# Router on unnormalised rows, gains folded into its weights, and a top-2 selection by all pairs

**Trace summary.** The page is one execution under the profiler, slowest core; times in us unless marked ns, Lnnn a source line. Parts: engine busy times, 40 slices in busy tenths (PEclk is TensorE's granted clock), DMA queues, the critical chain, the costliest instruction groups (busy, mean ns, idle before and its releaser), DMA issues.

```text
span 1306.1 us, 29798 instructions
## 1 busy us (share of the span) xinstructions
PE 1259.7 (96%) x13320; PEld 737.3 (56%) x13320; DVE 366.1 (28%) x485; ACT 246.3 (19%) x328; POOL 22.4 (2%) x37
## 2 busy tenths in 40 slices
PE   9999999999999999999999999999799999999775
PEld 6998888888989833453433643453243453354222
DVE  4776644444666520011010111011011101001102
ACT  5644544423573200000000000000000000000001
POOL 2000000000100000000000000000000000000000
PEclk9999999999999999999999999999999999999998
DMA  9843755423855989999999999999999999999995
GB/s 314 297 149 112 268 177 178 175 73 122 284 197 214 368 329 407 408 355 408 409 408 409 408 408 408 408 408 408 409 408 408 408 400 409 402 407 408 403 407 214
DMA packets 132070, 430.76 MB, mean 330 GB/s; under 512 B 12375, under 2 KB 18807, under 8 KB 131810
## 3 DMA queue, kind: packets, MB, share of 16 engines
q1 hardware_dynamic: 130354, 423.49, 83.7%
q0 software_dynamic: 1584, 5.33, 1.1%
HBM read 427.71 MB, written 2.11 MB: 329 GB/s over the span
## 4 chain that ended last, share of the span: by engine, by line
PE 86%; DMA 11%; DVE 1%; ACT 1%; SPq 0%; issue 0%; POOL 0%; POOLq 0%; DVEq 0%
PE psum L1871 34%; PE psum L1891 17%; PE psum L1392 9%; PE psum L1394 9%; PE psum L1393 9%; DMA ring<-in_moe_w 8%; DMA ring<-in_moe_w_end 2%; PE psum L1608 1%; PE psum L1845 1%; PE psum L1928 1%; PE psum L1820 1%; PE psum L1411 1%; PE psum L1744 0%; PE psum L1567 0%; SPq L503 0%
## 5 line engine op out<-in xcount | busy, mean ns | idle before, releaser
L1871 PE MATMUL psum<-ring,xe 128*32 128x512 f32 (+1 forms) x5376 | 519.7, 541 | 20.7 <-DMA ring<-in_moe_w 15.7
L1871 PEld LDWEIGHTS psum<-ring,xe 128*32 128x32 f32 x5376 | 168.9, 110 | 351.5 <-issue 270.8
L1891 PE MATMUL psum<-ring,gT 128*32 128x256 f32 x4640 | 260.6, 381 | 10.5 <-DMA ring<-in_moe_w 10.5
L1891 PEld LDWEIGHTS psum<-ring,gT 128*32 128x32 f32 x4640 | 147.9, 110 | 126.7 <-issue 19.1
L1253 DVE TENSOR_TENSOR gate<-gate,psum 128x768 f32<-128x768 f32 (+3 forms) x32 | 24.5, 766 | 527.5 <-ACT gate L819 527.5
L911 DVE TENSOR_TENSOR wlo<-raw,whi 128x2048 fp32r<-128x2048 f32 (+1 forms) x66 | 145.3, 2227 | 58.4 <-ACT whi L649 58.1
L819 ACT ACTIVATE gate<-psum 128x768 f32<-128x768 f32 (+3 forms) x32 | 21.1, 661 | 614.7 <-PE psum L1871 614.7
L649 ACT CAST whi<-raw 128x2048 fp32r<-128x2048 f32 (+1 forms) x66 | 120.2, 1862 | 56.5 <-PE psum L1394 32.5
L1392 PE MATMUL psum<-whi,f_hi 128*128 128x512 f32 (+1 forms) x320 | 123.8, 387 | 1.1 <-DVE wlo L911 0.9
L1394 PE MATMUL psum<-whi,f_lo 128*128 128x512 f32 (+1 forms) x320 | 121.4, 379 | 0.0
L1393 PE MATMUL psum<-wlo,f_hi 128*128 128x512 f32 (+1 forms) x320 | 121.3, 379 | 0.0
(11 more groups left out here) (238 smaller groups left out, 807.7 us busy)
## 6 DMA issues: line engine op xcount, KB each, us to landing
ring<-in_moe_w SPq DMA_DIRECT2D x608, 512.0 KB, 13.8
raw<-in_ffn_w SPq DMA_DIRECT2D x33, 1024.0 KB, 5.5
ring<-in_moe_w_end SPq DMA_DIRECT2D x64, 512.0 KB, 14.7
raw<-in_w_mix_in SPq DMA_DIRECT2D x21, 1024.0 KB, 7.1
raw<-in_w_mix_out SPq DMA_DIRECT2D x8, 1024.0 KB, 5.2
raw<-in_w_mix_in SPq DMA_DIRECT2D x4, 544.0 KB, 6.0
x<-in_x SPq DMA_DIRECT2D x2, 512.0 KB, 4.3
raw<-in_w_mix_in SPq DMA_DIRECT2D x2, 512.0 KB, 6.4
```

What stands on the lines that cost most here:

```text
L1871: ins = mm(banks(j, n)[o:o + 32, g, 0:2 * q].rearrange("p (i b c) -> p i b c", i=2, c=64), rows_[:, k * CAP + 32 * g:k * CAP + 32 * (g + 1 ...
L1891: ins = mm(bank[bk][32 * q:32 * (q + 1), at_:at_ + 256], gT[j % 2][:, a:a + 32], w[:, o:o + 256], start=j == 0 and n == 0 and at_ == 0, st ...
```

**Old kernel.**

| what | before |
|---|---|
| median of three runs | 1306.81 us (1305.81 to 1308.97) |
| profiled execution, its own time | 1308.07 us |
| its span in the profile | 1306.1 us |
| mean granted TensorE clock | 0.994 |
| PE, PEld busy | 1259.7 us (96%), 737.3 us (56%) |
| DVE, ACT, POOL busy | 366.1 us, 246.3 us, 22.4 us |
| bytes moved, mean rate | 430.76 MB, 330 GB/s |

**Computes.**

```python
def rmsnorm(x, g):
    xf = x.astype(jnp.float32)
    y = xf * lax.rsqrt(jnp.mean(xf * xf, axis=-1, keepdims=True) + EPS)
    return (y * g.astype(jnp.float32)).astype(x.dtype)
...
def moe_swiglu(h, w_router, w1, w3, w2):
    """Top-2-of-8 SwiGLU experts, softmax over the selected logits (Mixtral routing)."""
    logits = jnp.einsum('bsd,de->bse', h, w_router).astype(jnp.float32)
    top_val, top_idx = lax.top_k(logits, TOP_K)
    top_w = jax.nn.softmax(top_val, axis=-1)
    gates = jnp.sum(jax.nn.one_hot(top_idx, N_EXPERTS, dtype=jnp.float32) * top_w[..., None], axis=-2)
    out = jnp.zeros_like(h)
    for e in range(N_EXPERTS):
        out = out + gates[..., e:e + 1].astype(h.dtype) * swiglu(h, w1[e], w3[e], w2[e])
    return out
...
def reference(x, w_mix_in, w_mix_out, g_mix, rel_bias, gla_w_gate, gla_b_gate, gla_g_norm, conv_w,
              g_ffn, ffn_w1, ffn_w3, ffn_w2, moe_router, moe_w1, moe_w3, moe_w2, g_final):
...
    for layer in range(DEPTH):
        h = rmsnorm(x, g_mix[layer])
        u = h @ w_mix_in[layer]
...
        mixed = jnp.concatenate([att, go, cv], axis=-1)
        x = x + mixed @ w_mix_out[layer]

        h = rmsnorm(x, g_ffn[layer])
        if layer % 2 == 0:
            i = layer // 2
            f = swiglu(h, ffn_w1[i], ffn_w3[i], ffn_w2[i])
        else:
            i = layer // 2
            f = moe_swiglu(h, moe_router[i], moe_w1[i], moe_w3[i], moe_w2[i])
        x = x + f
    return rmsnorm(x, g_final)
```

**Modification.** The router's logits are formed from the rows as they stand after the residual. The gains of the second layer's second norm, a new input `g_cols`, are multiplied into the router's weights in the setup. The root of the mean square is a positive factor common to all logits of a row: it doesn't enter the selection, and is multiplied into the difference of the two highest logits (`gdiff`) and into the rows that the experts read, `xn_hi` and `xn_lo`. `h` of this norm now holds the rows times the gains, without the root. The squares of tile 0 are written to PSUM, those of tile 1 too, after tile 1's transposes have been read.

The selection takes all 64 differences of a row's logits at once, compares them with a threshold that breaks ties by index (`ties`), and adds up for each expert how many stand above it; fewer than 1.5 means chosen, fewer than 0.5 means highest. The separate columns of highest, second, and gate difference come after the first gather's selection matrix. Filler matmuls: of the eight-step loops' fillers three and, after the logits, four of ten remain. In the setup the splits of blocks 3 to 5 change places with the router's. Left out below are the signature, the new semaphore `router_scaled` and the table of small tiles' other lines.

```diff
--- before.py
+++ after.py
@@ -268,8 +268,8 @@
         conv_k = small[:, 72:84]
         gnorm = small[:, 84:86]
         logit = small[:, 88:104]
-        hot1, hot2, key, second = small[:, 104:120], small[:, 120:136], small[:, 136:152], small[:, 152:168]
-        m1, m2, r1, r2 = small[:, 168:170], small[:, 170:172], small[:, 172:174], small[:, 174:176]
+        g_cols = small[:, 184:192]
+        hot1, hot2, place_of, by_sign = small[:, 104:120], small[:, 120:136], small[:, 136:152], small[:, 152:168]
         gdiff, gexp, g1, g2 = small[:, 176:178], small[:, 178:180], small[:, 180:182], small[:, 182:184]
         chosen = nc.alloc_sbuf_tensor_at("chosen", [P, 16], F32R, offset=router_at + 256)
         router_parts = router[:].rearrange("p (k i e) -> p k i e", k=KD, i=2)
@@ -594,6 +595,7 @@
             pool.dma_start(gnorm, gla_g_norm).then_inc(params_loaded, 16)
             pool.dma_start(setup_router[:].rearrange("p (k e) -> p k e", k=KD),
                            moe_router[0].rearrange("(k p) e -> p k e", p=P)).then_inc(params_loaded, 16)
+            pool.dma_start(g_cols, g_cols_in).then_inc(params_loaded, 16)
             pool.wait_ge(ones_set, 3)
             gate_weights(0)
             pool.wait_ge(bias_sb, 1)
@@ -650,7 +652,8 @@
 
             def norm_squares(i, t):
                 act.wait_ge(x_ready, 2 * (i - 1) + t + 1) if i else act.wait_ge(x_loaded[t], 16)
-                nc.scalar.activation(h[:, t * D:(t + 1) * D], x[:, t * D:(t + 1) * D], ACT.Square,
+                to = h[:, t * D:(t + 1) * D] if i != 3 else psum[:, 512 * (0 if t else 6):512 * (2 if t else 8)]
+                nc.scalar.activation(to, x[:, t * D:(t + 1) * D], ACT.Square,
                                      accum_out=sq[:, t:t + 1]).then_inc(squares, 1)
                 act.wait_ge(squares, 2 * i + t + 1)
                 nc.scalar.activation(ms[:, t:t + 1], sq[:, t:t + 1], ACT.Copy, scale=1.0 / D, bias=EPS).then_inc(means, 1)
@@ -768,10 +771,13 @@
                     split(b + 19)
                 norm_squares(2 * l + 1, 0)
                 turn_hi(2 * l + 1, 0)
-                norm_squares(2 * l + 1, 1)
                 if l == 0:
+                    norm_squares(2 * l + 1, 1)
                     split(b + 20)
                 turn_hi(2 * l + 1, 1)
+                if l:
+                    act.wait_ge(hT_ready, 14)
+                    norm_squares(2 * l + 1, 1)
 
 
             def d_silu(c, t, turn=0, width=FC):
@@ -864,10 +870,10 @@
             nc.scalar.copy(setup_bias[0:NH, :], bank[4][0:NH, :]).then_inc(bias_sb, 1)
             split(1)
             split(2)
-            act.wait_ge(params_loaded, 64)
-            nc.scalar.copy(router_parts[:, :, 0, :], router_whole).then_inc(router_split, 1)
             for k in range(3, 6):
                 split(k)
+            act.wait_ge(router_scaled, 1)
+            nc.scalar.copy(router_parts[:, :, 0, :], router_whole).then_inc(router_split, 1)
             mixer(0)
             dense_chunk(0)
             dense_chunk(1)
@@ -878,7 +884,10 @@
             mixer(1)
             act.wait_ge(logit_ps, 1)
             for t in range(NT):
-                nc.scalar.copy(xn_hi[:, t * D:(t + 1) * D], h[:, t * D:(t + 1) * D]).then_inc(xn_h, 1)
+                act.wait_ge(roots, 6 + t + 1)
+                act.wait_ge(h_ready, 6 + t + 1)
+                nc.scalar.activation(xn_hi[:, t * D:(t + 1) * D], h[:, t * D:(t + 1) * D], ACT.Copy,
+                                     scale=rs[:, t:t + 1]).then_inc(xn_h, 1)
             act.wait_ge(gdiff_sb, 1)
             nc.scalar.activation(gexp, gdiff, ACT.Exp).then_inc(gexp_sb, 1)
             sweep_experts(0)
@@ -935,6 +944,21 @@
             def norm(i, t):
                 norm_row(i, t)
                 turn_lo(i, t)
+
+            def ties():
+
+                square = [P, EXPERTS, EXPERTS]
+                first = gate[1][:, 0:EXPERTS * EXPERTS].rearrange("p (a b) -> p a b", a=EXPERTS)
+                number = consts[:, K_IOTA:K_IOTA + EXPERTS]
+                link(nc.vector.tensor_tensor(first, number.rearrange("p (a b) -> p a b", a=1).broadcast_to(square),
+                                             number.rearrange("p (a b) -> p a b", b=1).broadcast_to(square), ALU.is_lt))
+                nc.vector.tensor_scalar(first, first, -float(np.finfo(np.float32).tiny), None, ALU.mult)
+
+            def gains_row(t):
+
+                dve.wait_ge(gains_loaded, 16 * 3)
+                nc.vector.tensor_tensor(h[:, t * D:(t + 1) * D], x[:, t * D:(t + 1) * D], g_row[:],
+                                        ALU.mult).then_inc(h_ready, 1)
 
             def ones_row(l):
 
@@ -1091,7 +1115,14 @@
                     ins.then_inc(x_ready, 1)
                     if t and l == 0:
                         split(b + 20)
-                    norm(2 * l + 1, t)
+                    if l == 0:
+                        norm(2 * l + 1, t)
+                    else:
+                        dve.wait_ge(x_ready, 4 + t + 1)
+                        gains_row(t)
+                        if t == 0:
+                            ties()
+                        turn_lo(2 * l + 1, t)
 
 
             def d_mult(c, t, turn=0, width=FC):
@@ -1165,30 +1196,20 @@
 
             def route():
                 dve.wait_ge(logit_ps, 1)
-                parts = bank[4][:, 0:64].rearrange("p (t i e) -> p t i e", t=NT, i=4)
-                link(nc.vector.tensor_copy(second.rearrange("p (t e) -> p t e", t=NT), parts[:, :, 1, :]))
-                link(nc.vector.tensor_tensor(logit.rearrange("p (t e) -> p t e", t=NT),
-                                             second.rearrange("p (t e) -> p t e", t=NT), parts[:, :, 0, :], ALU.add))
-                down = consts[:, K_DOWN:K_DOWN + EXPERTS]
-                for src, m, r, hot in ((logit, m1, r1, hot1), (second, m2, r2, hot2)):
-                    if src is second:
-                        link(nc.vector.scalar_tensor_tensor(second, hot1, -3.0e38, logit, ALU.mult, ALU.add))
-                    link(nc.vector.tensor_reduce(m, src.rearrange("p (t e) -> p t e", t=NT), AX, ALU.max))
-                    for t in range(NT):
-                        o = EXPERTS * t
-                        ins = nc.vector.scalar_tensor_tensor(key[:, o:o + EXPERTS], src[:, o:o + EXPERTS], m[:, t:t + 1],
-                                                             down, ALU.is_equal, ALU.mult)
-                        if t == 0:
-                            ins.then_inc(dve_step, 1)
-                            step[0] += 1
-                    link(ins)
-                    link(nc.vector.tensor_reduce(r, key.rearrange("p (t e) -> p t e", t=NT), AX, ALU.max))
-                    downs = consts[:, K_DOWN:K_DOWN + 2 * EXPERTS].rearrange("p (t e) -> p t e", t=NT)
-                    link(nc.vector.tensor_tensor(hot.rearrange("p (t e) -> p t e", t=NT), downs,
-                                                 r.rearrange("p (t e) -> p t e", e=1).broadcast_to([P, NT, EXPERTS]),
-                                                 ALU.is_equal))
-                nc.vector.tensor_tensor(chosen[:], hot1, hot2, ALU.add).then_inc(chosen_sb, 1)
-                nc.vector.tensor_tensor(gdiff, m2, m1, ALU.subtract).then_inc(gdiff_sb, 1)
+                parts = bank[4][:, 0:64].rearrange("p (t i e) -> p t e i", t=NT, i=4)[:, :, :, 0:2]
+                logits_ = logit.rearrange("p (t e) -> p t e", t=NT)
+                link(nc.vector.tensor_reduce(logits_, parts, AX, ALU.add))
+                every = [P, NT, EXPERTS, EXPERTS]
+                versus_ = gate[0][:, 0:NT * EXPERTS * EXPERTS].rearrange("p (t a b) -> p t a b", t=NT, a=EXPERTS)
+                other = logit.rearrange("p (t a b) -> p t a b", t=NT, a=1).broadcast_to(every)
+                own = logit.rearrange("p (t a b) -> p t a b", t=NT, b=1).broadcast_to(every)
+                link(nc.vector.tensor_tensor(versus_, other, own, ALU.subtract))
+                flat = gate[0][:, 0:NT * EXPERTS * EXPERTS].rearrange("p (t c) -> p t c", t=NT)
+                least = gate[1][:, 0:EXPERTS * EXPERTS].rearrange("p (t c) -> p t c", t=1)
+                link(nc.vector.tensor_tensor(flat, flat, least.broadcast_to([P, NT, EXPERTS * EXPERTS]), ALU.is_gt))
+                link(nc.vector.tensor_reduce(place_of.rearrange("p (t e) -> p t e", t=NT), versus_, AX, ALU.add))
+                nc.vector.tensor_scalar(chosen[:], place_of, 1.5, None, ALU.is_lt).then_inc(chosen_sb, 1)
+                link(nc.vector.tensor_scalar(hot1, place_of, 0.5, None, ALU.is_lt))
 
                 dve.wait_ge(place_ps, 1)
                 dve.wait_ge(chosen_sb, 1)
@@ -1196,8 +1217,15 @@
                 link(nc.vector.tensor_scalar(place1, place1, -1.0, None, ALU.add))
                 pick_rows(0)
                 for t in range(NT):
-                    rest(xn_lo[:, D * t:D * (t + 1)], h[:, D * t:D * (t + 1)], xn_hi[:, D * t:D * (t + 1)], xn_h, t + 1,
-                         xn_ready)
```

(55 more changed lines are left out.)

**Estimate beforehand.** From about 441 us a serial chain over the second row tile and the weight stream's full ring limit the kernel in turn. 3.4 + 1.4 = 4.8 us, less 0.6 for clock, gives about 4.2 gained: 1302.6 us, range 1299 to 1306.5.

**After the run.** The kernel needs nearly the same time, 0.28% less.

The changed kernel takes 1303.94 us (median of 8 runs, 1301.85 to 1306.94); the kernel before, run beside it, 1307.26 us (8 runs, 1305.81 to 1309.12). The ratio is 0.9972, 95% interval 0.9962 to 0.9981: 3.7 us faster (2.5 to 5.0). The profiled execution of the changed kernel took 1301.85 us, the fastest of its eight, with a span of 1300.1 us; that of before took 1308.07 us. So the two traces show 6.0 us between their ends, which is more than the change is worth on average.

What follows compares the result with a forecast made beforehand.

Steps and rivals of the forecast that it cites:

- The end moves with the stall near 461 us: Weight stream, 461 to 466 us: an earlier first expert gains up to roughly the stall's length, some 4 us plus thinner stream.
- The norm off the chain saves 3.4 us: Second row tile: with raw rows the transposes start at once, not after the norm from 443.08 to 446.46; saves 3.4 us.
- The selection saves 1.4 us: Expert selection after the router: five steps replace fourteen, 1.4 us in place of 2.8 us, at 0.3 us per 128 elements.
- Square, root and scaled copies run beside the router: Rest of the second tile's norm: runs beside the router and ends before the gather needs it; no separate size given.
- The clock takes 0.6 us: Gather and placement: fewer fillers may lower the granted clock, losing one or two us, or win some; 0.6 us taken off.
- The rival named in the prediction: Router to first expert: thinner filler halves the clock from about 446 us, losing over 4.8 us; 1309 us; chance of slower 0.07.

**Why the prediction came out as it did.**

**Main cause.** The kernel became 3.7 us faster (ratio 0.9972, 0.9962 to 0.9981) because the first expert starts earlier: the router's logits are ready 3.0 us earlier and the selection takes 1.4 us in place of 2.8. The weights' ring of 21 slots is full at that time, and SyncE's queue waits for the first expert's matmuls to release the first slots (its next loads went out at 464.25 us before and at 458.21 us after, 6.0 us earlier); each microsecond of an earlier expert is a microsecond less of that stall. In the profiled executions, before, 6.2 us of streaming were lost between 436 and 520 us (378 GB/s against 408), after, 0.2 us (407 GB/s). In the traces of eight kernels (these two and six variants), the end came 803.1 to 803.5 us after the first expert's first down projection, whatever was done ahead of it.

**Point by point.**

- *The end moves with the stall near 461 us.* Right, and the size was somewhat short: the forecast put the stall at some 4 us and a thinner stream behind it; the two together were 6.2 us. In the profiled pair the changed kernel used all of it. Whether a still earlier expert would gain more isn't known. The stream stalls a second time, at 554 to 569 us, because the ring is full again, and that could shrink in its turn, but no variant started the expert earlier than the changed kernel did.
- *The norm off the chain saves 3.4 us.* The mechanism was right, the term a little large: the logits came 3.0 us earlier, 3.2 us against tile 0's transposes. TensorE still had tile 0's router matmuls to finish, and took up tile 1's transposes 0.2 us after the rows were ready.
- *The selection saves 1.4 us.* Right: 2.84 us became 1.38, and a step on 128 elements took 0.29 us where the estimate was 0.3.
- *Square, root and scaled copies run beside the router.* Right: the root was done at 447.2 us and the scaled high copies at 449.2, and the gather started at 450.05 without a wait for them.
- *The clock takes 0.6 us.* This is the step that was weakest. 4.4 us of chain less 3.7 us measured leaves 0.7 us, with an interval from -0.6 to 1.9, so the net is near the forecast. That is in part luck, as it is the difference of two larger effects that the prediction didn't size. Removing the filler matmuls alone from the kernel before made it 4.6 us slower (ratio 1.0035, 1.0022 to 1.0048), where the prediction gave one or two. With TensorE busy 1.07 of 4 us while it waited for the norm, the granted clock fell to half, 1.2 in place of 2.4 GHz, and stayed there for about 20 us. The profiled execution of the changed kernel escapes most of that (3.4 us at half clock). Its shorter chain also has shorter gaps to fill: tile 1's transposes follow tile 0's router matmuls without a gap (busy 4.00 us at 442 to 446 us), where the kernel before with the thinner filler waited 3.0 us for the norm. By the ratios, on top of the thinner filler the norm is worth 5.1 us (1.0035 to 0.9996) and the selection another 3.1 us (0.9996 to 0.9972), in the middle both more than the 3.0 and 1.4 us that they take off the chain; with about 2 us either way on each, the intervals just reach down to these.
- *Parts by themselves.* With the norm moved and the old selection kept, the kernel took 1306.82 us, ratio 0.9996: the 3 us of chain were there, but TensorE idled for 1.9 us of the 2.8 us selection, and the gather ran at half clock (7.03 us for what had taken 5.28). Six more filler matmuls in that idle time, with the chain untouched, brought it to a ratio of 0.998, and the mean clock of its runs from 0.9921 to 0.9949 (up to 0.0008 of it can be the chip's). With the new selection alone the ratio was 0.998 too, though the ten fillers, which outlast this selection, let only 0.5 us come off the chain; in its profiled execution the clock stayed full, where the kernel before had lost 3.4 us to 6.9 us at half clock.
- *The rival named in the prediction*, a clock that falls at about 446 us and stays at half into the first expert, is what the kernel before does with the thinner filler (1312.24 us). In the profiled execution of the changed kernel it didn't happen. Four of its eight runs had a mean clock of 0.992 against the profiled one's 0.995, and no trace shows how the clock fell in those.

The Trainium skill, "TensorE: Matmul & The Clock Gate", section "What's actually happening", says that the throttled state is the default and that activity releases it. These runs agree: the granted clock fell after the stretches with TensorE busy 1.07 and 2.09 of 4 us, and came back while it was busy all the time; but it fell after much busier stretches too (3.92 of 4 us, with ten fillers after the logits of the changed kernel). The same section of the Trainium skill calls it run-variable how many matmuls run at the slower clock. A spread from run to run shows here too: 23 runs of the kernel before had mean clocks from 0.993 to 0.998, and their spans averaged 1306.5 us for the eleven at 0.994 or less, 1304.9 us for the twelve above.

**What stays open.** Whether the end is held by the stream's stall or by TensorE's own work after the first expert's start isn't separated. Twelve more filler matmuls ahead of the changed kernel's first gather were meant to tell, but both moved together in that trace: the first down projection came 2.6 us later, and 2.7 us of streaming were lost in place of 0.2. More filler in the changed kernel raised its mean clock from 0.9934 to 0.9951 and changed nothing in the time (ratio 0.997 against 0.9972), since it delayed the experts' placement by 0.9 us. The changed kernel's own runs show what the clock is worth in it: the four with a mean clock of 0.992 took 1304.33 to 1306.94 us, the four with 0.993 to 0.996 took 1301.85 to 1303.56. The clock's net share of the result is bounded by sums, and no run measured it alone. The runs of the changed kernel and those of the variants are separate sets, the variants' from two chips, so their mean clocks compare only roughly.

**What to carry to other kernels.**

Work that is taken out of a serial chain ahead of a streaming stage was worth here what it shortened the stall of the stream, and the stall can be measured as bytes missing over the stretch. Filler that keeps TensorE's clock up belongs in the waits of such a chain, and has to be fitted again when the waits change: too little cost 2 to 5 us here, and fillers that outlast the wait delay the chain by what they outlast (0.9 us here, which a higher clock made up for). One profiled execution can differ from the mean by more than the change: the profiled pair here showed 6.0 us where eight runs showed 3.7.

**What the runs showed of the hardware.**

The busy share alone doesn't tell where the granted clock falls. With ten fillers after the logits of the changed kernel, TensorE was busy 3.92 and 3.99 of 4 us at 446 to 454 us and waited for nothing, and its clock fell at about 452 us and stayed at half until about 458. With the selection alone changed, it was busy 4.00 and 3.91 of 4 us in the same windows, and the clock stayed at 1.00. The kernel before, busy 3.72 and 3.49 of 4 us there with waits of 0.3 and 0.5 us, lost its clock at about 456 us and took it back at about 463 us. What makes the difference isn't shown. Twelve filler matmuls, 2.6 us of work at full clock and on the path, left the changed kernel's time as it was (ratio 0.9965 against 0.9972), its mean clock being 0.9962 against 0.9934. VectorE's small operations depend on their size far less than in proportion here: 0.17 us for 16 elements, 0.21 for 49, 0.29 for 128, so that five steps, three of them on 128 elements, took half the time of fourteen small ones (1.4 against 2.8 us).
